# HGRN heads 2 to 7 projected in pairs of 128-column units by seven block products, with the lower bound of the forget gate applied on ScalarE

## The chip, the cores and the metric

The kernel runs on one core of one Trainium2 chip, in one launch. The metric is the device time of one execution in microseconds (us), the median of several. A core has five engines, each with its own in-order queue: TensorE (PE, with its weight loads as PEld), VectorE (DVE), ScalarE (ACT), GpSimd (POOL) and SyncE (SP), which here issues nearly all of the transfers. They wait for each other by semaphores only.

## What is computed

Two blocks of a network over 1024 tokens of width 1024, all in float32. The first is an HGRN2 mixer and a squared-ReLU MLP, the second a convolution and retention mixer and another such MLP. The change touches the first mixer alone:

```python
proj = h @ w_in                                   # h = rmsnorm(x): 1024 x 1024, w_in: 1024 x 4096
q, f, i, g = jnp.split(proj, 4, axis=-1)
log_f = jnp.logaddexp(jnp.log(lb), jnp.log1p(-lb) + jax.nn.log_sigmoid(ff))   # f = lb + (1 - lb) sigmoid(ff)
k = (1.0 - lb) * jax.nn.sigmoid(-ff)
qf = jax.nn.silu(q) * (HGRN_HEAD_DIM ** -0.5)
# per head of 128, S_t = diag(f_t) S_{t-1} + k_t v_t^T ; o_t = S_t^T q_t
o = o * lax.rsqrt(jnp.mean(o * o, axis=-1, keepdims=True) + NORM_EPS)
o = o * out_norm * jax.nn.silu(g)
x = x + o @ w_out
```

## The kernel before

Activations lie transposed, 128 features (a tile) by 1024 tokens, and tokens are worked on in two halves of 512. A *unit* is 128 columns of a weight matrix: 8 k-tiles of 128 by 128. A float32 matrix product is made of three passes over rounded parts, high by high, high by low and low by high (lines 955, 956, 957), so that a unit takes 24 matmuls of 512 columns for each half of the tokens (`product`, `tiles`). Units arrive by one 512 KB transfer each into two slots, `w_raw`; GpSimd rounds a unit to its high part and subtracts for its low part (`split_unit`, lines 706 and 710). The four product banks `prod_ps` hold the sums, and VectorE takes each out by a multiplication with the tokens' inverse norm (lines 1811 and 1979).

The first mixer has three units a head, for the value, the forget gate and the query: units 0 to 23 for heads 0 to 7 (`U_IN1`), then eight units of the output gate (`U_G1`). Iteration n of `hgrn_iteration` projects head n, while the scores of head n - 1 are built and head n - 2 is finished. The scores of a head are built in levels L0 to L7. In each, TensorE makes a small product into one of two side banks (`level`, lines 1008 and 1096), VectorE multiplies keys and queries by decays (`grow`, lines 1921 and 1931) and puts the scores of the level into place (lines 1941 and 1953), and ScalarE gathers the operand of the next level into `hgrn_mixed` (`gather`, lines 2896 and 2897). A level thus waits for the gather of the one before (`level_mixed`) and for its side bank to be emptied (`side_taken`); L0 waits for `qk_ready`, which VectorE gives after it has multiplied the second half of the query by its sigmoid (`second(5)`, line 1989). The finishing steps are turns of v and k, products of keys and values, a chain of seven state updates on VectorE (`states`, lines 2016 and 2020), the outputs, a norm, and a turn back. On TensorE these steps stand at fixed places between product groups, by two lists: `mids` (in the middle of a product of 24 matmuls) and `ends` (after it). The order of every engine's work is that of the code; nothing is scheduled at build time.

The forget gate takes two sigmoids on ScalarE (lines 2948 and 2949) and two passes on VectorE (lines 2063 and 2064), which apply the lower bound `lb`.

The second block's input projection (`U_PAIRED` to `U_OUT2`) works differently: two units at once, as 256 columns (`paired`). Of the eight k-tiles the upper four are multiplied plainly (12 matmuls for each unit and half). For the lower four, the 2 by 2 blocks of the weights (two columns of units by two halves of the k-tiles) and of the operand (two halves of k-tiles by two halves of the tokens) go through Winograd's scheme of seven block products in place of eight, 6 matmuls each. It needs sums of weight blocks (made and split on GpSimd, rounded on ScalarE, `split_paired`), sums T1 to T4 of operand blocks, which are made once, four copies of partial sums out of the banks by ScalarE (`in_copy`), and a few additions on VectorE (lines 1787 and 1797).

## Time and profile before

| | |
|---|---|
| median of 3 runs | 2268.04 us (2267.93 to 2269.16) |
| the profiled execution | 2269.89 us, of which the span is 2268.1 us |
| busy share of the span | PE 99%, PEld 83%, DVE 72%, ACT 40%, POOL 53% |
| granted TensorE clock | 0.999 of the full clock |

The span runs from the first to the last instruction in the profile. Busy shares are averages over stages with different limits, so each stage has to be looked at by itself: the first mixer's heads lie between about 50 and 450 us of the span. Matmuls are pipelined, and the length given for one covers more than its share of the array; the distance from one start to the next tells what a matmul costs.

### The profile page before, as it was taken

What the parts mean: (1) busy time and instruction counts of PE and PEld (TensorE: products, weight loads), DVE (VectorE), ACT (ScalarE), POOL (GpSimd) and SP (SyncE); (2) the same over time, 40 slices, a digit from 0 to 9 for tenths busy, and PEclk for the clock granted to TensorE, in tenths of its full rate; (3) what the DMA queues carried; (4) which work ended last, traced back from release to release, by engine and by line L of the source; (5) the groups of instructions that cost most, each with busy time, mean ns of one, the idle gap of its engine ahead of it and who ended that gap; (6) DMA issues with size and microseconds to landing.
All of it is one profiled execution on the core that took longest, in us unless ns stands there. A gap on an engine that the chain in (4) does not pass through costs nothing.

```text
span 2268.1 us, 32503 instructions
## 1 busy us (share of the span) xinstructions
PE 2255.4 (99%) x10798; PEld 1886.9 (83%) x10798; DVE 1639.1 (72%) x2304; ACT 898.2 (40%) x1467; POOL 1202.4 (53%) x1357
## 2 busy tenths in 40 slices
PE   9999999999999999999999999999999999999998
PEld 7888888888888888888888888888888888888887
DVE  7666666856778778776666777666787787787766
ACT  5233333324535434443432224322453454344433
POOL 4332323234566566656546665764556665666562
PEclk9999999999999999999999999999999999999999
DMA  4101110124264555455313211112335545554553
GB/s 158 38 29 38 29 37 28 38 75 148 93 210 147 181 185 200 140 195 187 112 56 113 73 38 38 56 56 93 130 131 186 208 143 185 185 190 146 198 197 140
DMA packets 59722, 273.82 MB, mean 121 GB/s; under 512 B 7152, under 2 KB 10352, under 8 KB 41712
## 3 DMA queue, kind: packets, MB, share of 16 engines
q1 hardware_dynamic: 58512, 269.99, 34.8%
q10 hardware_dynamic: 1120, 2.65, 0.3%
q8 instruction: 54, 0.88, 0.2%
q14 instruction: 36, 0.29, 0.0%
HBM read 210.75 MB, written 61.87 MB: 120 GB/s over the span
## 4 chain that ended last, share of the span: by engine, by line
PE 93%; DVE 3%; DVEq 1%; POOL 1%; ACT 1%; DMA 1%; issue 0%; SPq 0%; POOLq 0%; ACTq 0%
PE prod_ps L955 10%; PE prod_ps L957 10%; PE prod_ps L956 10%; PE prod_ps L1221 8%; PE prod_ps L1223 8%; PE prod_ps L1222 8%; PE side_ps L1221 7%; PE side_ps L1223 7%; PE side_ps L1222 7%; PE side_ps L1096 2%; PE side_ps L1008 2%; PE prod_ps L1647 2%; PE prod_ps L1649 2%; PE prod_ps L1648 2%; PE prod_ps L1635 2%; PE prod_ps L1637 2%
## 5 line engine op out<-in xcount | busy, mean ns | idle before, releaser
L955 PE MATMUL prod_ps<-operand_hi,w_hi 128*128 128x512 f32 x984 | 393.0, 399 | 2.5 <-DVE operand_lo L1824 1.6
L957 PE MATMUL prod_ps<-operand_hi,w_lo 128*128 128x512 f32 x984 | 384.5, 391 | 0.0
L956 PE MATMUL prod_ps<-operand_lo,w_hi 128*128 128x512 f32 x984 | 383.5, 390 | 0.0
L706 POOL CAST w_hi<-w_raw 128x1024 fp32r<-128x1024 f32 x59 | 64.8, 1099 | 467.0 <-PE prod_ps L957 409.4
L751 POOL TENSOR_TENSOR w_lo<-w_raw,w_hi 128x256 fp32r<-128x256 f32 x168 | 155.4, 944 | 128.3 <-ACT w_hi L3045 127.6
L710 POOL TENSOR_TENSOR w_lo<-w_raw,w_hi 128x256 fp32r<-128x256 f32 x236 | 216.7, 948 | 4.7
L955 PEld LDWEIGHTS prod_ps<-operand_hi,w_hi 128*128 128x128 f32 x984 | 185.1, 188 | 39.8 <-DVE operand_lo L1824 2.1
L957 PEld LDWEIGHTS prod_ps<-operand_hi,w_lo 128*128 128x128 f32 x984 | 184.8, 188 | 40.1
L956 PEld LDWEIGHTS prod_ps<-operand_lo,w_hi 128*128 128x128 f32 x984 | 185.2, 188 | 35.7
L751 POOL TENSOR_TENSOR w_lo<-w_s,w_hi 128x256 fp32r<-128x256 f32 x168 | 129.1, 772 | 141.9 <-ACT w_more_hi L3053 116.5
L2256 DVE TENSOR_TENSOR x_res<-prod_ps,x_res 128x512 f32<-128x512 f32 x130 | 89.0, 684 | 95.0 <-PE prod_ps L1223 95.0
L3045 ACT ACTIVATE w_hi<-w_raw 128x512 fp32r<-128x512 f32 x114 | 71.1, 628 | 190.4 <-PE side_ps L1223 78.7
L2256 DVE TENSOR_TENSOR x_res<-side_ps,x_res 128x512 f32<-128x512 f32 x182 | 122.4, 683 | 27.4 <-PE side_ps L1223 23.3
L3049 ACT ACTIVATE w_hi<-w_s 128x512 fp32r<-128x512 f32 x114 | 72.0, 631 | 162.6 <-DVE w_s L2140 162.6
L751 POOL TENSOR_TENSOR w_s_lo<-w_s,w_more_hi 128x256 fp32r<-128x256 f32 x168 | 123.8, 758 | 0.0
L2241 DVE TENSOR_TENSOR wino_lo<-wino,wino_hi 128x1024 fp32r<-128x1024 f32 x78 | 110.5, 1429 | 11.4 <-ACT wino_hi L3116 9.3
L3053 ACT ACTIVATE w_more_hi<-w_s 128x512 fp32r<-128x512 f32 x114 | 71.9, 633 | 86.7 <-DVE w_s L2150 86.7
L1931 DVE TENSOR_TENSOR hgrn_kq<-hgrn_kq,hgrn_decay 128x1024 f32<-128x1024 f32 x48 | 59.3, 1235 | 50.8 <-PE side_ps L1096 49.1
L2896 ACT ACTIVATE hgrn_mixed<-hgrn_kq 128x256 f32<-128x256 f32 x56 | 23.8, 425 | 170.3 <-DVE hgrn_kq L1931 126.1
L751 POOL TENSOR_TENSOR w_a_lo<-w_raw,w_more_hi 128x256 fp32r<-128x256 f32 x84 | 69.4, 826 | 37.3 <-ACT w_more_hi L3056 37.3
L2140 DVE TENSOR_TENSOR w_s<-w_s,w_raw 128x256 f32<-128x256 f32 x114 | 78.2, 686 | 8.5
L3116 ACT ACTIVATE wino_hi<-wino 128x1024 fp32r<-128x1024 f32 x78 | 80.9, 1055 | 4.6 <-DVE wino L2245 2.9
(450 smaller groups left out, 6336.8 us busy)
## 6 DMA issues: line engine op xcount, KB each, us to landing
w_raw<-stream SPq DMA_DIRECT2D x202, 512.0 KB, 3.7
x_park<-x_res SPq DMA_DIRECT2D x45, 1024.0 KB, 8.3
x_res<-x_park SPq DMA_DIRECT2D x45, 1024.0 KB, 6.8
swapped<-op_park SPq DMA_DIRECT2D x39, 1024.0 KB, 5.1
op_park<-swapped SPq DMA_DIRECT2D x6, 1024.0 KB, 7.9
x_in<-x_t SPq DMA_DIRECT2D x16, 256.0 KB, 5.6
x_res<-x_t SPq DMA_DIRECT2D x8, 512.0 KB, 4.6
end_park<-x_res SPq DMA_DIRECT2D x4, 1024.0 KB, 4.3
```

The source lines that it names most:

```text
L710: low = nc.gpsimd.tensor_tensor(w_lo[:, slot, ks], w_raw[:, slot, ks], w_hi[:, slot, ks].bitcast(F32), ALU.subtract)
L751: return nc.gpsimd.tensor_tensor(dst, src, high.bitcast(F32), ALU.subtract)
L955: nc.tensor.matmul(into, w_h, a_h, start=(k == 0), stop=False)
L956: nc.tensor.matmul(into, w_h, a_l, start=False, stop=False)
L957: last = nc.tensor.matmul(into, w_l, a_h, start=False, stop=(k == KT - 1))
L1221: nc.tensor.matmul(into, w_h, a_h, start=first and kk == 0, stop=False, skip_group_check=not first)
L1222: nc.tensor.matmul(into, w_h, a_l, start=False, stop=False, skip_group_check=not first)
L1223: mm = nc.tensor.matmul(into, w_l, a_h, start=False, stop=kk == 1, skip_group_check=not first)
L2140: nc.vector.tensor_tensor(made[:, 2:4], made[:, 0:2], raw[:, 0:2], ALU.subtract).then_inc(w_sum, 1)
L2241: nc.vector.tensor_tensor(op_lo[op][:], src, op_hi[op][:].bitcast(F32), ALU.subtract).then_inc(s_ready, 1)
L2256: nc.vector.tensor_tensor(x_res[:, m, tokens(half)], src, x_res[:, m, tokens(half)], ALU.add).then_inc(down_taken, 1)
L3116: nc.scalar.activation(op_hi[op][:], src, ACT.Copy).then_inc(s_high, 1)
```

## The change

Units 0 to 5 (heads 0 and 1) stay as they were. Units 6 to 23, those of heads 2 to 7, become nine pairs that go through `paired`, which both stages now share by a record of their tiles and semaphores (`PairedStage`, `in1` and `in2`). In TensorE's code `paired` is the function printed above with `in_prod`, `in_copied`, `in_parts`, `PAIR_BANKS` and the like read from that record; `reordered` is -1 for `in1`, so that its last pair has the order of the others. Two heads are three pairs, and the `mids` and `ends` of two iterations are spread over the places between the product groups of three pairs (`hgrn_steps`, `two_heads`), with other lists for even and for odd heads. The loops over heads are written out.

The sums T1 to T4 are made from x in iteration 1 by ScalarE (`first_operands`, `in1_high`) and VectorE (`in1_combine`, `in1_low`). T4 takes the place of tiles 0 and 1 of the second half of the operand, which the output gate's units need; they are made again from a second load of x at the end (`x_12`, `high_12`, `low_12`). VectorE's copies of product banks become additions to ScalarE's copies for three of the four halves of a pair (`got`). The lower bound is now applied by an Identity activation in `f_sigmoids`; the key's factor goes into the query's, which `second` applies by two operations of 256 elements where there was one of 512. The host lays the weights of such a pair out as a pair's blocks (`pair_columns`).

```diff
...
+            load_units(2, U_G1 + 2)
+            sp.wait_ge(in1.prod, 7 * (IN1_PAIRS - 1) + 2)
+            for m in range(2):
+                sp.dma_start(x_12[:, m], x_t[m, :, HALF:S]).then_inc(x_12_back, 16)
+            load_units(U_G1 + 2, U_OUT1)
...
-            split_units(4, U_OUT1 + 2)
+            split_units(4, U_PAIRED1)
+            for j in range(IN1_PAIRS):
+                split_paired(in1, j)
+            split_units(U_G1, U_OUT1 + 2)
...
+                if n >= HEADS1 or n < 2:
+                    mids = [turn_v_and_last_level, turn_k, kv_then_second_level, lambda: newer_level(3), None,
+                            lambda: newer_level(6)]
+                    ends = [lambda: newer_level(0), lambda: newer_level(1), None, out_then_fourth_level,
+                            lambda: newer_level(5), back]
+                elif n % 2 == 0:
+                    mids = [turn_v_and_last_level, turn_k, chunk_kv, None, lambda: newer_level(4), lambda: newer_level(5)]
+                    ends = [lambda: newer_level(0), lambda: newer_level(1), lambda: newer_level(2), third_level_then_out,
+                            None, sixth_level_then_back]
+                else:
+                    mids = [None, lambda: newer_level(0), kv_then_second_level, lambda: newer_level(3), None, None]
+                    ends = [turn_v_and_last_level, keys_then_first_level, None, out_then_fourth_level,
+                            lambda: newer_level(5), sixth_level_then_back]
+                return mids, ends
...
+            def two_heads(n):
+                steps = [hgrn_steps(n + k, k) for k in range(2)]
+                mids, ends = steps[0][0] + steps[1][0], steps[0][1] + steps[1][1]
+                for p in range(3):
+                    m0, m1, m2, m3 = mids[4 * p:4 * p + 4]
+                    e0, e1, e2, e3 = ends[4 * p:4 * p + 4]
+                    paired(in1, (3 * n - U_PAIRED1) // 2 + p,
+                           {"P2": m0, "c11": e0, "P6": m1, "c12": e1, "P7": m2, "c22": e2, "P4": m3, "c21": e3})
...
-            with pe.Fori(2, HEADS1 // 2) as i:
-                hgrn_iteration(i * 2, 0, i=i)
-                hgrn_iteration(i * 2 + 1, 1, i=i)
+            hgrn_iteration(1, 1)
+            for n in range(2, HEADS1, 2):
+                two_heads(n)
...
+            def first_two(s, j):
+                dve.wait_ge(s.copied, 4 * j + 3)
+                nc.vector.tensor_tensor(s.c[2][:], s.c[2][:], s.c[1][:], ALU.add)
...
-                    nc.vector.tensor_tensor(in_c[2][:], in_c[2][:], in_c[1][:], ALU.add)
+                    if s is in2:
+                        first_two(s, j)
                     dve.drain()
...
+            dve.drain()
+            nc.vector.tensor_scalar(lb[:, 2], lb[:, 4], float(P) ** -0.5, None, ALU.mult)
...
-                    grow(b, number)
+                    scores_first = number == LEVELS - 2 and b == 1 and 2 <= n < HEADS1
+                    if not scores_first:
+                        grow(b, number)
...
+                    if scores_first:
+                        grow(b, number)
...
                         dve.wait_ge(q_sig, n * 2 + (j - 3))
-                        q = h_part(par, True, j - 4)
-                        last = nc.vector.tensor_tensor(q, q, by_chunk(sig[:, j - 4]), ALU.mult)
+                        if j == 5:
+                            dve.wait_ge(gates, n * 2 + 2)
+                        half = halves_of(u + 2)[j - 4]
+                        q = h_part(par, True, half)
+                        for o in range(2):
+                            last = nc.vector.scalar_tensor_tensor(q[:, :, o], q[:, :, o], lb[:, 2, n:n + 1],
+                                                                  by_chunk(sig[:, half])[:, :, o], ALU.mult, ALU.mult)
...
+                if 2 <= n < HEADS1:
+                    level(par, LEVELS - 1)
+                    group(0)
+                    newer_level(0)
+                    if par:
+                        group(1)
+                        newer_level(1)
+                    else:
+                        first_pair_of(u)
+                        newer_level(1)
+                        group(1)
+                    states()
+                    newer_level(2)
+                    group(2)
+                    newer_level(3)
+                    if par:
+                        first_pair_of(u + 1)
+                    group(3)
+                    newer_level(4)
+                    norm_factor(n - 1)
+                    group(4)
+                    newer_level(5)
+                    normed(n)
+                    if not par:
+                        first_pair_of(u + 2)
+                    newer_level(6)
+                    second(4)
+                    if n == HEADS1 - 1:
+                        low_12()
+                    group(5)
+                    second(5)
+                    return
+                if older:
+                    level(par, LEVELS - 1)
+                if n == HEADS1 + 1:
...
+            def in1_combine(op, m, half, other):
+                if op == T1:
+                    dve.wait_ge(in1.scaled, 2)
+                for kk in range(2):
+                    last = nc.vector.scalar_tensor_tensor(
+                        in1.raw[op][:, kk], x_in[:, x_in_at[m + kk], tokens(half)], gain[:, G_MIX1, m + kk:m + kk + 1],
+                        in1.raw[other][:, kk], ALU.mult, ALU.subtract)
+                last.then_inc(in1.t_made, 1)
+            def in1_low(op, n):
+                dve.wait_ge(in1.t_high, n)
+                nc.vector.tensor_tensor(in1.lo[op][:], in1.raw[op][:], in1.hi[op][:].bitcast(F32), ALU.subtract
+                                        ).then_inc(in1.t_ready, 1)
+            def low_12():
+                dve.wait_ge(high_12_back, 2)
+                for m in range(2):
+                    nc.vector.scalar_tensor_tensor(
+                        lo[0][:, m, HALF:S], x_12[:, m], gain[:, G_MIX1, m:m + 1],
+                        hi[0][:, m, HALF:S].bitcast(F32), ALU.mult, ALU.subtract).then_inc(b12_back, 1)
             hgrn_iteration(0, 0)
             load_masks()
-            for n in range(1, 4):
+            for n in range(1, HEADS1):
                 hgrn_iteration(n, n % 2)
...
+                    act.wait_ge(s.t_ready, 4)
+                nc.scalar.activation(s.c[c][:], prod_ps[:, s.banks[j][name]], ACT.Copy).then_inc(s.copied, 1)
...
+            def f_sigmoids(n, part):
+                unit, par = 3 * n + 1, n % 2
+                half = halves_of(unit)[part]
+                act.wait_ge(*written(unit, half))
+                f = h_part(par, False, half)
+                kept = h_d[0][:, tokens(half)]
+                nc.scalar.activation(by_chunk(kept), f, ACT.Sigmoid)
+                nc.scalar.activation(f, f, ACT.Sigmoid, scale=-1.0)
+                act.drain()
+                nc.scalar.activation(kept, kept, ACT.Identity, bias=lb[:, 3, n:n + 1], scale=lb[:, 4, n:n + 1]
+                                     ).then_inc(gates, 1)
...
+            def high_12():
+                act.wait_ge(x_12_back, 32)
+                act.wait_ge(prod, 2 * U_G1 - 2)
+                for m in range(2):
+                    nc.scalar.activation(hi[0][:, m, HALF:S], x_12[:, m], ACT.Copy, scale=gain[:, G_MIX1, m:m + 1]
+                                         ).then_inc(high_12_back, 1)
...
+            def even_iteration(n, j):
+                copy_p1(in1, j)
+                if n > 2:
+                    q_sigmoid(n - 1, 1)
+                copy_p5(in1, j)
+                take_v(n)
+                if n == 2:
+                    in_high_more(in1, j)
+                in_high_raw(in1, j + 1)
+                newer_gather(n, 1)
+                copy_u2(in1, j)
+                take_k(n)
+                in_high_s12(in1, j + 1)
+                copy_u3(in1, j)
+                newer_gather(n, 2)
+                newer_gather(n, 3)
+                in_high_more(in1, j + 1)
+                f_sigmoids(n, 0)
+                newer_gather(n, 4)
+                copy_p1(in1, j + 1)
+                f_sigmoids(n, 1)
+                take_o(n)
+                copy_p5(in1, j + 1)
+                newer_gather(n, 5)
+                root(n, one_norm)
+                in_high_raw(in1, j + 2)
+                q_sigmoid(n, 0)
+                copy_u2(in1, j + 1)
+                newer_gather(n, 6)
+                in_high_s12(in1, j + 2)
+                take_back(n)
+                newer_gather(n, LEVELS - 1)
+                copy_u3(in1, j + 1)
+            def odd_iteration(n, j):
+                take_v(n)
+                q_sigmoid(n - 1, 1)
+                in_high_more(in1, j)
+                newer_gather(n, 1)
+                take_k(n)
+                copy_p1(in1, j)
+                newer_gather(n, 2)
+                copy_p5(in1, j)
+                newer_gather(n, 3)
+                in_high_raw(in1, j + 1)
+                copy_u2(in1, j)
+                f_sigmoids(n, 0)
+                newer_gather(n, 4)
+                in_high_s12(in1, j + 1)
+                f_sigmoids(n, 1)
+                take_o(n)
+                newer_gather(n, 5)
+                copy_u3(in1, j)
+                root(n, one_norm)
+                q_sigmoid(n, 0)
+                newer_gather(n, 6)
+                in_high_more(in1, j + 1)
+                if n == HEADS1 - 1:
+                    high_12()
+                newer_gather(n, LEVELS - 1)
...
+    def pair_columns(blocks, first, end):
+        for n in range(first, end, 2):
+            columns = np.concatenate([w[:, col:col + P] for w, _, col in blocks[n:n + 2]], axis=1)
+            blocks[n:n + 2] = [pair_unit(columns, 0, 0), upper_unit(columns, X_WINO * P, 0)]
...
```

On TensorE the seam between an even and the following odd head shows what is moved. `hgrn_v_t` is the turn of v of the older head, the first `hgrn_mixed` product is its level L7, `hgrn_kq` by itself is L0 of the newer head (the wait with `qk_ready`), then come the turn of k (`level_fed`) and L1 (`hgrn_mixed` again). Before:

```order
L1014 MATMUL side_ps<-ident,hgrn_v_t_77 128x128 [waits evac,side_taken_even]
L1014 MATMUL side_ps<-ident,hgrn_v_t_77 128x128 x7
L1096 MATMUL side_ps<-hgrn_kq_79,hgrn_mixed 128x128 [waits side_taken_odd,level_mixed]
...
L1008 MATMUL side_ps<-hgrn_kq_78 128x128 [waits side_taken_even,qk_ready]
...
L1014 MATMUL side_ps<-ident,hgrn_kq_79 128x128 [waits side_taken_odd,level_fed]
...
L1096 MATMUL side_ps<-hgrn_kq_78,hgrn_mixed 128x128 [waits side_taken_even,level_mixed]
```

Twelve product matmuls stand in each of the three gaps between L7, L0, the turn of k and L1. The same place in the change, with the last block product of the pair (its weights are `in_more_hi` and `in_a_lo`) and the plain product behind it:

```order
L1108 MATMUL side_ps<-ident,hgrn_v_t_77 128x128 [waits evac,side_taken_even]
L1108 MATMUL side_ps<-ident,hgrn_v_t_77 128x128 x7
L1189 MATMUL side_ps<-hgrn_kq_79,hgrn_mixed 128x128 [waits side_taken_odd,level_mixed]
...
L1328 MATMUL prod_ps<-operand_hi,in_more_hi 128x512 [waits in1_copied]
...
L1102 MATMUL side_ps<-hgrn_kq_78 128x128 [waits side_taken_even,qk_ready]
...
L1108 MATMUL side_ps<-ident,hgrn_kq_79 128x128 [waits side_taken_odd,level_fed]
L1189 MATMUL side_ps<-hgrn_kq_78,hgrn_mixed 128x128 [waits side_taken_even,level_mixed]
```

L0 now stands six matmuls behind L7, and between L0 and L1 stand twelve and the turn of k, where there were twenty-four and the turn of k.

On VectorE the same seam before, from the query's second half on (`sig`), through the older head's L7 (`hgrn_decay_88`) and the newer head's L0 (`hgrn_f`) to the first copy of a product bank:

```order
L1979 TENSOR_TENSOR hgrn_kq_79<-prod_ps,inv_rms 128x2x2x128 [waits prod]
L1989 TENSOR_TENSOR hgrn_kq_79<-hgrn_kq_79,sig 128x2x2x128 [waits q_sig]
...
L1931 TENSOR_TENSOR hgrn_kq_78<-hgrn_kq_78,hgrn_decay_88 128x2x8x64 [waits side_done]
L1932 TENSOR_TENSOR hgrn_decay_89<-hgrn_decay_88 128x8
L1953 COPY_PREDICATED hgrn_scores_80<-masks,side_ps 128x4x64 x2
...
L1921 TENSOR_TENSOR hgrn_kq_79<-hgrn_kq_79,hgrn_f 128x4x2x128 [waits side_done]
L1941 TENSOR_TENSOR hgrn_scores_81<-side_ps,ident 128x1024
...
L1811 TENSOR_TENSOR hgrn_v_t_76<-prod_ps,inv_rms 128x512 [waits prod]
```

The same seam in the change:

```order
L1930 TENSOR_TENSOR in_c_215<-prod_ps,in_c_215 128x512 [waits in1_prod]
L2131 TENSOR_TENSOR hgrn_kq_78<-in_c_215,inv_rms 128x2x2x128
L2145 SCALAR_TENSOR_TENSOR hgrn_kq_78<-hgrn_kq_78,lb,sig 128x2x128 [waits gates,q_sig]
L2145 SCALAR_TENSOR_TENSOR hgrn_kq_78<-hgrn_kq_78,lb,sig 128x2x128
L2076 TENSOR_TENSOR hgrn_kq_79<-hgrn_kq_79,hgrn_decay_88 128x2x8x64 [waits side_done]
L2077 TENSOR_TENSOR hgrn_decay_89<-hgrn_decay_88 128x8
L2100 COPY_PREDICATED hgrn_scores_81<-masks,side_ps 128x4x64 x2
L1930 TENSOR_TENSOR in_c_216<-prod_ps,in_c_216 128x512 [waits in1_prod,in1_copied]
L1954 TENSOR_TENSOR hgrn_v_t_77<-in_c_216,inv_rms 128x512
L2066 TENSOR_TENSOR hgrn_kq_78<-hgrn_kq_78,hgrn_f 128x4x2x128 [waits side_done]
L2088 TENSOR_TENSOR hgrn_scores_80<-side_ps,ident 128x1024
```

The taking of the first half of v, now two operations, has moved between L7 and L0, and the query's product is two operations.

## Rows read from the trace of the kernel before

**Rows 1.** The page, part 4: the chain that ended last, shares of the span.

```profile
PE 93%; DVE 3%; DVEq 1%; POOL 1%; ACT 1%; DMA 1%; issue 0%; SPq 0%; POOLq 0%; ACTq 0%
```

**Rows 2.** Busy time by window, L0 to next L0: start:end, length, each engine's us.

```profile
190.18:238.71 48.53, 48.53 (x285) 42.39 (x285) 32.34 (x51) 16.34 (x28) 13.39 (x15) 1.00 0.12 34
```

**Rows 3.** Waits, 50 to 450 us, those of TensorE: us, times, longest.

```profile
PE side_ps L1008 <- DVE hgrn_kq L1989: 0.2, 1, 0.2
```

**Rows 4.** Timeline of TensorE's queue: start, length, engine, line, operation.

```profile
41.12 0.39 PE L955 MATMUL prod_ps<-operand_hi,w_hi 128*128 128x512 f32 x1
...
49.96 0.39 PE L955 MATMUL prod_ps<-operand_hi,w_hi 128*128 128x512 f32 x1
...
59.16 0.48 PE L955 MATMUL prod_ps<-operand_hi,w_hi 128*128 128x512 f32 x1
59.48 0.40 PE L956 MATMUL prod_ps<-operand_lo,w_hi 128*128 128x512 f32 x1
```

**Rows 5.** Groups, TensorE, 1290 to 1530 us (second block's pairs): busy, mean ns, idle before.

```profile
L1635 PE MATMUL prod_ps<-in_t_hi,in_more_hi 128*128 128x512 f32 x40 | 16.2, 406 | 0.0
```

**Rows 6.** Groups, DVE, 50 to 440 us: the two passes of the lower bound.

```profile
L2063 DVE TENSOR_SCALAR hgrn_f<-hgrn_f,lb 128x1024 f32<-128x1024 f32 x7 | 5.6, 804 | 0.0
L2064 DVE TENSOR_SCALAR hgrn_kq<-hgrn_kq,lb 128x1024 f32<-128x1024 f32 x7 | 5.2, 746 | 0.0
```

**Rows 7.** Groups, DVE, 1330 to 1480 us, the second block's pairs.

```profile
L1787 DVE TENSOR_TENSOR in_c<-prod_ps,in_c 128x512 f32<-128x512 f32 x19 | 13.1, 687 | 16.0 <-PE prod_ps L1649 14.2 <-PE prod_ps L1637 1.3 <-issue 0.2
L1797 DVE TENSOR_TENSOR in_c<-in_c,in_c 128x512 f32<-128x512 f32 x6 | 6.6, 1098 | 0.1
L1899 DVE TENSOR_TENSOR o_keep<-o_keep,tok_rms 128x1024 f32<-128x1024 f32 x2 | 3.2, 1612 | 0.1
```

**Rows 8.** Timeline of ACT: a query sigmoid, a taking of v.

```profile
184.60 0.63 ACT L2942 ACTIVATE sig<-hgrn_kq 128x512 f32<-128x512 f32 x1 [0.67 <-DVE hgrn_kq L1979]
186.56 1.02 ACT L2908 ACTIVATE hgrn_v<-side_ps 128x1024 f32<-128x1024 f32 x1 [1.32 <-PE side_ps L1014]
```

**Rows 9.** Timeline of GpSimd: the split of one unit.

```profile
149.86 1.04 POOL L706 CAST w_hi<-w_raw 128x1024 fp32r<-128x1024 f32 x1 [11.48 <-PE prod_ps L957]
150.97 4.11 POOL L710 TENSOR_TENSOR w_lo<-w_raw,w_hi 128x256 fp32r<-128x256 f32 x4
```

**Rows 10.** Chain over 90 to 240 us: small products of TensorE.

```profile
141.64 1.78 PE side_ps L1008 x16
...
186.52 0.89 PE side_ps L1096 x8
```

**Rows 11.** One line, DVE: duration ns, min, median and max.

```profile
L1989 DVE TENSOR_TENSOR hgrn_kq<-hgrn_kq,sig x16: 691/1227/1258, 47.1 to 380.1; 128x512 f32<-128x512 f32 x16
```

**Rows 12.** Timeline of DVE over one head: L0, L1, the states, L2, L7.

```profile
143.47 1.23 DVE L1921 TENSOR_TENSOR hgrn_kq<-hgrn_kq,hgrn_f 128x1024 f32<-128x1024 f32 x1 [2.14 <-PE side_ps L1008]
144.61 1.22 DVE L1941 TENSOR_TENSOR hgrn_scores<-side_ps,ident 128x1024 f32<-128x1024 f32 x1
...
150.63 1.34 DVE L1931 TENSOR_TENSOR hgrn_kq<-hgrn_kq,hgrn_f 128x1024 f32<-128x1024 f32 x1 [4.02 <-PE side_ps L1096]
...
154.61 0.69 DVE L1811 TENSOR_TENSOR hgrn_v_t<-prod_ps,inv_rms 128x512 f32<-128x512 f32 x1
...
158.16 1.23 DVE L1931 TENSOR_TENSOR hgrn_kq<-hgrn_kq,hgrn_decay 128x1024 f32<-128x1024 f32 x1
...
187.45 1.22 DVE L1931 TENSOR_TENSOR hgrn_kq<-hgrn_kq,hgrn_decay 128x1024 f32<-128x1024 f32 x1 [0.95 <-PE side_ps L1096]
...
188.82 0.78 DVE L1953 COPY_PREDICATED hgrn_scores<-masks,side_ps 128x256 f32<-128x256 uint8 x2
```

**Rows 13.** Timeline of ACT: the two instructions of a gather.

```profile
159.42 0.42 ACT L2896 ACTIVATE hgrn_mixed<-hgrn_kq 128x256 f32<-128x256 f32 x1 [6.65 <-DVE hgrn_kq L1931]
159.74 0.41 ACT L2897 ACTIVATE hgrn_mixed<-hgrn_kq 128x256 f32<-128x256 f32 x1
```

**Rows 14.** Timeline of DVE: an operation of eight elements on the lower bound.

```profile
37.20 0.61 DVE L1855 TENSOR_SCALAR lb<-lb 128x8 f32<-128x8 f32 x1
```

More of the change, by code:

```diff
@@ L31 @@
 from contextlib import ExitStack
+from dataclasses import dataclass
 import numpy as np
@@ new lines, in first_iteration, with first_operands @@
+            def first_iteration():
+                for part in range(NH):
+                    f_sigmoids(0, part)
+                for part in range(NH):
+                    q_sigmoid(0, part)
+            def first_operands():
+                for op, half in ((T1, 0), (T3, 1)):
+                    for m in range(2):
+                        last = nc.scalar.activation(in1.raw[op][:, m], x_in[:, x_in_at[m], tokens(half)], ACT.Copy,
+                                                    scale=gain[:, G_MIX1, m:m + 1])
+                    last.then_inc(in1.scaled, 1)
```

806 lines of the change are left out of this document (446 added, 360 removed).

## The prediction

> **What bounds the kernel now.** I read the chain of waits first, then one head's busy times, TensorE's waits, and its queue instruction by instruction. The chain is 93% TensorE [rows 1]. From one head's L0 to the next 48.53 us pass, and TensorE is busy in all of them, at the full granted clock (1.00, the level of 2.4 GHz), while VectorE works 32.34 us, ScalarE 16.34 and GpSimd 13.39 [rows 2]. Over all heads TensorE waits for VectorE once, for 0.2 us, at L0 of head 0 [rows 3]. So in this stage time is the number of TensorE instructions, as long as no other engine's chain becomes longer than the work that lies between its ends. Forty starts of product matmuls, from 41.12 to 49.96, are 8.84/39 = 0.2267 us apart; behind a group of small products the first distance is 0.32 (59.16 to 59.48), so each return costs 0.09 more [rows 4].
>
> **What is removed.** A pair has 4 plain groups of 12 and 7 block products of 6, 90 matmuls where two units had 96. Nine pairs: 54 x 0.2267 = 12.24 us. The small products remain; they stand in 18 groups for two heads where there were 20, so 6 returns less over three times two heads, 6 x 0.09 = 0.5 us. Gross 12.8 us, 4.26 for two heads.
>
> That the pairs themselves run without gaps is seen in the second block: the idle time in front of their block products is 0.0, their mean 406 ns, as of the other matmuls [rows 5]. There, though, no L0 to L7 stand between them.
>
> **What is added, engine by engine.** For two heads VectorE has 2 x 32.34 = 64.7 us; the lower bound's passes go, 2 x (0.80 + 0.75) = 3.1 [rows 6]; nine additions to banks at 0.69 and three sums at 1.10 come, 9.5 [rows 7]: 71 of some 92.8 us. ScalarE has 32.7; 12 copies, nine roundings of 512 and three of 256, and four Identity operations come, at most 28 x 0.63 = 17.6 [rows 8]: 50. In its new order no table load stands next to Identity. GpSimd's splits of six units, 26.8, become, for three pairs, three times 15 subtractions or additions and two half casts, at 1.03 (4.11/4) and 0.52 a piece [rows 9] at most 50. No engine is full; what decides is order and latency.
>
> In iteration 1 eight combinations of T and four low parts come on VectorE, which then has neither states nor a norm. I count them as hidden behind TensorE's six products there. The cover ends at S1 x T1 of the first pair, 6 matmuls behind unit 5; if the operand is late there, it costs up to 2 us, once. The second load of x waits for the second product of the last pair, and its two tiles are needed some 60 matmuls, 13.6 us, and half a gate unit later; SP's load of unit 26 behind it isn't wanted before. Nothing.
>
> **The seam between an even and the following odd head** is the tightest place. Times from the end of the turn of v, as durations give them.
> TensorE: L7 takes 0.89 [rows 10], the block product 6 x 0.2267 + 0.09 = 1.45, so L0 could begin at 2.34.
> ScalarE's order has the taking of v ahead of the query's second sigmoid: 0.04 + 1.02 + 0.63 = 1.69 [rows 8].
> VectorE then multiplies the query, two operations of 256 elements. No row shows them; the operation of 512 took 0.69 to 1.26 [rows 11]. I take 0.8, as the lower with one more start. L0 begins at about 2.55, 0.2 late.
> The Trainium skill (VectorE: DVE Perf Modes, "The TRN2 errata") counts an operation of two float32 inputs as (elements + 151) cycles of 0.96 GHz; it gives the 0.69 of the row for 512, and twice 0.42 for the two of 256; the sum by it would be 0.1 us higher in all.
> VectorE's next work is L7 of the older head, 187.45 to 189.60, 2.15 [rows 12]; then the taking of v, 0.69 + 0.69 and a drain of 0.1; then L0: 1.14 to the second operation's start and 1.22 for it [rows 12]. That is 2.5 + 0.1 + 2.15 + 1.5 + 2.36 = 8.6, and L1 needs the side bank which that last operation empties. TensorE would be at L1 after L0's 1.78 [rows 10], twelve matmuls and a return (2.81) and the turn of k (0.78, an estimate as 7/8 of 0.89): 2.34 + 1.78 + 2.81 + 0.78 = 7.7. So 0.9 us are lost here for two heads. At best (0.69 for the query, no drains seen) 0.6. At worst the query takes 1.26, and three operations with two inputs from SBUF are stretched as in the second block, where the norm's product took 1.61 [rows 7] against 1.22 for a multiplication of its size here [rows 12], 0.39, 0.4 and 0.39 more: 0.9 + 0.5 + 1.2 = 2.6. I take 1.0.
>
> **L2 to L3.** In an odd head the product of keys and values stands right in front of L2, so behind it VectorE has the states and L2's multiplication, and ScalarE a gather, before L3. Before, the product of v's second half and the states took 154.61 to 158.16; without that product's 0.61 it is 2.94; 1.23 follow [rows 12] and 0.73 for the gather [rows 13]: 4.9, with starts 5.05. TensorE has L2 (0.89), eighteen matmuls and a return (4.17): 5.06. Nothing is left over: 0, or 0.4 where the multiplication is stretched. In an even head twelve matmuls lie between the product and L2, but VectorE comes from L1 (150.63 to 154.61, 3.98), takes a half in two operations (1.5) and makes the states: 3.98 + 1.5 + 2.94 + 1.23 + 0.73 + 0.1 = 10.5 behind L1. TensorE needs 1.45 for a block product, 1.56 for keys and values (7/8 of L0's 1.78, an estimate), 2.81, 0.89 and 4.17, 10.9. Slack 0.4; if three of these are stretched by 0.4, 0.8 lost. Together I take 0.2 (0 to 1.2).
>
> **The sum.** For two heads 1.2 lost (0.6 to 3.8), three times 3.6 (1.8 to 11.4). Behind the last pair unit 24 is split only when the pair's sixth count of products is over, 1.04 + 4.11 [rows 9] = 5.15, and TensorE has twelve matmuls, L6 and a turn, 2.81 + 0.89 + 0.89 = 4.6: 0.6, or nothing at GpSimd's mean of 13.39/3 = 4.5 a unit [rows 2]; I take 0.3. At the start one more operation on eight elements stands ahead of the first norm, at most 0.6 [rows 14], partly behind the early product; the two passes of 0.80 and 0.75 that held head 0's query leave, and ScalarE's two Identities come: 0.2 (-0.3 to 0.6). The profiled execution had 2269.89 us, span 2268.10; 2269.89 - 12.8 + 3.6 + 0.3 + 0.2 = 2261.2. The median of the runs is 1.85 below the profiled execution, so 2259.4 for it. At the ends of all bounds: 2268.04 - 12.8 + 1.8 - 0.3 = 2256.7 and 2268.04 - 12.8 + 11.4 + 0.6 + 0.6 = 2267.8.
>
> **Rivals.** *All hidden.* TensorE has waited for almost nothing in either stage [rows 3, 5], and the small differences above are of the size of what I can't see. Then 2268.04 - 12.8 = 2255.2. Against it: the chain at the seam is long by 0.6 even with the best durations.
>
> *Stretched VectorE.* GpSimd is busy up to 50 of 93 us instead of 27 of 97, and its subtractions of S3, S4 and A22 begin just when ScalarE has rounded them, behind the query's sigmoid at the seam. The rows show operations with two SBUF inputs at 1.61 for 1.22 and, of one line, at 1.23 in the median with 0.69 at best [rows 7, 11, 12]. Everything at the upper bounds is 11.4: 2267 to 2268, no change that can be told. For it the median; against it that the stretch holds only where both run, and that additions from a product bank stay at 0.69 [rows 7]. The Trainium skill (GPSIMD Engine Reference, "Key points") says that GpSimd shares its SBUF interfaces with VectorE and collides with operations of two SBUF inputs; by that rule, which 1.61 for 1.22 agrees with, this case would be met at every subtraction.
>
> *VectorE becomes the bound.* With stretched products its two-head sum is 71 + 16 x 0.39 for growing keys + 14 x 0.4 for other products = 83. It idles 16.2 us of a head now [rows 2], always behind a product of TensorE. If half of these waits stay, because each level must go through three engines, 83 + 16.2 = 99.2 against 97.06: 2.1 slower for two heads, 2268.04 + 6.4 = 2274. It decides from 14 us of kept waits on. Against it: places between levels are six to eighteen matmuls of other work, in which those waits are not on the path.
>
> *It doesn't remove what it says.* Were block products of 128 by 512 slower at changing banks, time would stay at 2268; rows 5 speak against it.
>
> **How the numbers follow.** The forecast, some 1 to 2 us lost for two heads (2258 to 2262.5), 0.50; all hidden 0.22; stretched VectorE (2263 to 2268.5) 0.18; VectorE as the bound 0.06; nothing removed 0.04. Of no change I speak within 0.2%, 4.5 us, about what a measurement can tell; it begins at 2263.5. Faster: 0.50 + 0.22 + 0.05 = 0.77; within: 0.13 + 0.04 = 0.17; slower 0.06. For eight in ten the range takes in all hidden and most of the stretched case: 2255.2 to 2266.5.
>
> **What would show it.** Right: two heads in about 94 us where they took 97.06; TensorE's waits at L0 and L1 of odd heads, on ScalarE's sigmoid, the query's product and the score product of L0, 0.5 to 2 us a time, and hardly any in even heads; 54 product matmuls less; TensorE's clock at 1.00. Wrong: waits at copies or parts of weights, which I counted as ready; a first pair that waits for T1; levels of even heads that wait for `hgrn_mixed`; or VectorE busy over 80 us in two heads.

## The result and the profile after

The changed kernel takes 2276.24 us (median of 7 runs, 2274.93 to 2278.37), the kernel before 2268.36 (7 runs on the same chip): ratio 1.0034, 95% interval 1.0022 to 1.0046. It is slower by about 8 us, where 9 less were forecast, and lies outside the range. TensorE does have 54 matmuls less (10744 for 10798); the time went into waits. First the chain of what ended last, which answers to [rows 1]:

```profile
PE 89%; DVE 5%; DVEq 2%; ACT 1%; issue 1%; POOL 0%; SPq 0%; DMA 0%; ACTq 0%; POOLq 0%
```

Four points of TensorE have gone to VectorE and the queues. The windows say how much that is; the columns are those of [rows 2], the first two stretches run from L0 of head 3 to L0 of head 5 and on to that of head 7 (97.06 us each before), and the last two lie behind iteration 1:

```profile
198.41:295.19 96.78, 94.19 (x550) 81.41 (x548) 77.11 (x115) 46.71 (x84) 46.86 (x51) 1.00 0.11 33
295.19:392.86 97.67, 93.31 (x543) 80.33 (x542) 77.45 (x113) 45.14 (x80) 43.72 (x44) 1.00 0.12 35
101.00:103.00 2.00, 2.00 (x10) 1.82 (x10) 1.67 (x5) 0.00 (x0) 2.00 (x4) 0.55 0.00 0
103.00:105.00 2.00, 2.00 (x8) 1.52 (x7) 2.00 (x2) 0.00 (x0) 1.92 (x3) 0.59 0.67 174
```

Two heads took 96.8 and 97.7 us instead of the 94 forecast, VectorE worked 77 us in them instead of 71, and in the two stretches of 2 us behind iteration 1 the mean granted clock was 0.55 and 0.59: TensorE ran at the lower level (1.2 GHz) for most of them. TensorE's waits from 30 to 470 us, which answer to [rows 3] (us in total, times, longest):

```profile
PE side_ps L1189 <- DVE hgrn_scores L2088: 4.6, 3, 1.5
PE side_ps L1102 <- ACT hgrn_v L3176: 2.3, 1, 2.3
PE side_ps L1189 <- ACT hgrn_mixed L3165: 2.3, 1, 2.3
PE side_ps L1102 <- DVE hgrn_kq L2145: 1.9, 3, 0.6
PE side_ps L1108 <- DVE o_keep L2045: 1.9, 4, 0.7
PE side_ps L1128 <- DVEq L1990: 1.2, 1, 1.2
PE prod_ps L1049 <- POOL w_lo L801: 1.2, 1, 1.2
```

In the order of the rows these are L1 at the three seams between an even and the following odd iteration ("odd heads" in these texts), L0 of head 1, a level of head 0 in iteration 1, L0 at the three seams, four turns back, the norm's sums at the start, and unit 24. A wait costs more than its row says, since the matmuls around it are drawn out too. So I add them up by distances of starts, less the usual distance. TensorE's queue in iteration 1 (columns as in [rows 4]):

```profile
78.68 0.39 PE L1051 MATMUL prod_ps<-operand_hi,w_lo 128*128 128x512 f32 x1
81.36 1.16 PE L1189 MATMUL side_ps<-hgrn_kq,hgrn_mixed 128*128 128x128 f32 x8 [2.29 <-ACT hgrn_mixed L3165]
...
97.11 0.39 PE L1342 MATMUL prod_ps<-operand_hi,w_lo 128*128 128x512 f32 x1
99.85 2.51 PE L1102 MATMUL side_ps<-hgrn_kq 128*128 128x128 f32 x16 [2.35 <-ACT hgrn_v L3176]
102.02 0.77 PE L1328 MATMUL prod_ps<-in_t_hi,w_hi 128*128 128x512 f32 x1
102.59 0.63 PE L1329 MATMUL prod_ps<-in_t_lo,w_hi 128*128 128x512 f32 x1
103.02 0.63 PE L1330 MATMUL prod_ps<-in_t_hi,w_lo 128*128 128x512 f32 x1
103.44 0.63 PE L1328 MATMUL prod_ps<-in_t_hi,w_hi 128*128 128x512 f32 x1
```

2.68 and 2.74 us stand where 0.23 is usual [rows 4]: 2.45 and 2.51 lost. Behind the second, products start 0.43 apart, twice the usual 0.2267; with a longer L0 that is 1.6 more. Iteration 1 thus costs 6.6 us. For two heads the window from 198.41 loses 3.6 against the same two heads without waits (93.20 in order_split_short below): 0.9 at L0, 1.85 at the turn of k and L1, 0.7 at the turn back, 0.15 at L3. The window from 295.19 loses 5.5: the same, 1.4 more at unit 24 and its turn back, and about 0.5 at the other turns back.

What holds TensorE at 81.36 is seen in ScalarE's queue (the number in brackets is the idle time ahead, and what ended it):

```profile
77.71 0.63 ACT L3210 ACTIVATE hgrn_f<-hgrn_kq 128x512 f32<-128x512 f32 x1 [4.78 <-DVE hgrn_kq L2131]
78.25 0.62 ACT L3211 ACTIVATE hgrn_kq<-hgrn_kq 128x512 f32<-128x512 f32 x1
78.93 0.81 ACT L3213 ACTIVATE hgrn_f<-hgrn_f,lb 128x512 f32<-128x512 f32 x1
79.65 1.04 ACT L3221 ACTIVATE in_t_hi<-in_t 128x1024 fp32r<-128x1024 f32 x1
80.60 0.40 ACT L3164 ACTIVATE hgrn_mixed<-hgrn_kq 128x256 f32<-128x256 f32 x1
80.90 0.40 ACT L3165 ACTIVATE hgrn_mixed<-hgrn_kq 128x256 f32<-128x256 f32 x1
```

The gather's operand was there at 75.92 (VectorE's L2076 began at 74.16 and took 1.76). ScalarE sat idle 4.78 us, waiting for the forget gate's second half, with the gather behind it, and then did that half and the rounding of T3 first. Now the seam, the query's sigmoid on ScalarE first and VectorE's queue around it second:

```profile
245.72 0.63 ACT L3202 ACTIVATE sig<-hgrn_kq 128x512 f32<-128x512 f32 x1 [0.24 <-DVE hgrn_kq L2131]
```

```profile
239.88 1.80 DVE L2076 TENSOR_TENSOR hgrn_kq<-hgrn_kq,hgrn_decay 128x1024 f32<-128x1024 f32 x1
241.60 0.70 DVE L2077 TENSOR_TENSOR hgrn_decay<-hgrn_decay 128x16 f32<-128x16 f32 x1
242.44 1.70 DVE L2145 SCALAR_TENSOR_TENSOR hgrn_kq<-hgrn_kq,lb,sig 128x256 f32<-128x256 f32 x2
244.21 0.69 DVE L1930 TENSOR_TENSOR in_c<-prod_ps,in_c 128x512 f32<-128x512 f32 x1
244.99 0.69 DVE L2131 TENSOR_TENSOR hgrn_kq<-in_c,inv_rms 128x512 f32<-128x512 f32 x1
246.38 0.88 DVE L2145 SCALAR_TENSOR_TENSOR hgrn_kq<-hgrn_kq,lb,sig 128x256 f32<-128x256 f32 x2 [0.70 <-ACT sig L3202]
247.36 1.57 DVE L2076 TENSOR_TENSOR hgrn_kq<-hgrn_kq,hgrn_decay 128x1024 f32<-128x1024 f32 x1
...
253.08 1.22 DVE L2088 TENSOR_TENSOR hgrn_scores<-side_ps,ident 128x1024 f32<-128x1024 f32 x1
```

VectorE has no idle time ahead of 245.7: it is late, and the sigmoid waits 0.24 us for it. Its products of two SBUF operands took 1.57 and 1.80 us, where such a growth took 1.22 to 1.34 in [rows 12], and one of 16 elements 0.70 (0.17 at 182 us of the kernel before).

### The profile page after: what moved, and what is told of

Same layout as the page of the kernel before. It is cut to its first block, busy times and chain, and to the rows that moved or that the text cites. A ratio compares the mean times of both kernels' runs of the same rounds, so it can differ in the third digit from the quotient of the medians.

```text
span 2275.1 us, 32482 instructions
## 1 busy us (share of the span) xinstructions
PE 2247.9 (99%) x10744; PEld 1877.9 (83%) x10744; DVE 1686.3 (74%) x2355; ACT 951.3 (42%) x1565; POOL 1263.8 (56%) x1420
## 4 chain that ended last, share of the span: by engine, by line
PE 89%; DVE 5%; DVEq 2%; ACT 1%; issue 1%; POOL 0%; SPq 0%; DMA 0%; ACTq 0%; POOLq 0%
PE prod_ps L1463 8%; PE prod_ps L1464 8%; PE prod_ps L1465 8%; PE side_ps L1464 7%; PE side_ps L1465 7%; PE side_ps L1463 7%; PE prod_ps L1049 6%; PE prod_ps L1051 6%; PE prod_ps L1050 6%; PE prod_ps L1340 3%; PE prod_ps L1342 3%; PE prod_ps L1341 3%; PE prod_ps L1330 2%; PE prod_ps L1328 2%; PE prod_ps L1329 2%; PE side_ps L1189 2%
## 5 line engine op out<-in xcount | busy, mean ns | idle before, releaser
L1049 PE MATMUL prod_ps<-operand_hi,w_hi 128*128 128x512 f32 x696 | 274.9, 395 | 3.4 <-POOL w_lo L801 1.5
L1051 PE MATMUL prod_ps<-operand_hi,w_lo 128*128 128x512 f32 x696 | 271.4, 390 | 0.0
L1050 PE MATMUL prod_ps<-operand_lo,w_hi 128*128 128x512 f32 x696 | 271.0, 389 | 0.0
L842 POOL TENSOR_TENSOR w_lo<-w_raw,w_hi 128x256 fp32r<-128x256 f32 x168 | 155.1, 943 | 129.4 <-ACT w_hi L3399 128.9
L797 POOL CAST w_hi<-w_raw 128x1024 fp32r<-128x1024 f32 x41 | 44.9, 1095 | 269.7 <-PE prod_ps L1051 168.6
L801 POOL TENSOR_TENSOR w_lo<-w_raw,w_hi 128x256 fp32r<-128x256 f32 x164 | 157.2, 990 | 3.3
L1049 PEld LDWEIGHTS prod_ps<-operand_hi,w_hi 128*128 128x128 f32 x696 | 130.7, 188 | 31.5 <-DVE operand_lo L1968 2.3
L1051 PEld LDWEIGHTS prod_ps<-operand_hi,w_lo 128*128 128x128 f32 x696 | 130.6, 188 | 27.8
L1050 PEld LDWEIGHTS prod_ps<-operand_lo,w_hi 128*128 128x128 f32 x696 | 130.8, 188 | 26.1
L1340 PE MATMUL prod_ps<-operand_hi,w_hi 128*128 128x512 f32 x320 | 128.0, 400 | 0.0
L1342 PE MATMUL prod_ps<-operand_hi,w_lo 128*128 128x512 f32 x320 | 125.2, 391 | 0.0
L1341 PE MATMUL prod_ps<-operand_lo,w_hi 128*128 128x512 f32 x320 | 124.7, 390 | 0.0
L2076 DVE TENSOR_TENSOR hgrn_kq<-hgrn_kq,hgrn_decay 128x1024 f32<-128x1024 f32 x48 | 67.9, 1415 | 22.6 <-PE side_ps L1189 20.7
```

The lines of the kernel that those rows point to most:

```text
L801: low = nc.gpsimd.tensor_tensor(w_lo[:, slot, ks], w_raw[:, slot, ks], w_hi[:, slot, ks].bitcast(F32), ALU.subtract)
L842: return nc.gpsimd.tensor_tensor(dst, src, high.bitcast(F32), ALU.subtract)
L1049: nc.tensor.matmul(into, w_h, a_h, start=(k == 0), stop=False)
L1050: nc.tensor.matmul(into, w_h, a_l, start=False, stop=False)
L1051: last = nc.tensor.matmul(into, w_l, a_h, start=False, stop=(k == KT - 1))
L1340: nc.tensor.matmul(into, w_h, a_h, start=first, stop=False, skip_group_check=not start)
```

## The experiments

Two theories. **Q** (queue order): the losses come from places in in-order queues where ready work stands behind work that isn't. **S** (stretch): they come from VectorE's operations, lengthened while GpSimd works. All runs were timed against the kernel before on the same chip (its medians there are 2268.05 to 2268.82).

**iter1_act_order.** On ScalarE in iteration 1:

```diff
-                f_sigmoids(1, 1)
                 in1_high(T3, 2)
                 newer_gather(1, 5)
+                f_sigmoids(1, 1)
...
                 newer_gather(1, LEVELS - 1)
+                take_v(2)
                 q_sigmoid(1, 1)
...
```

> Theory Q (queue order): in iteration 1 ScalarE's queue holds instructions that are ready behind others that are not: the gather for level L5 behind the second half of the forget gate, and the taking of v of head 0 behind the rounding of T4 and two copies. Moving both forward removes TensorE's waits of 2.29 and 2.35 us there and with them the fall of the granted clock behind them (about 1.9 us more); L0 of head 1 then still waits some 0.8 us for the query's product: 2276.2 - 5.7 = 2270.5. Theory S (VectorE stretched by GpSimd): VectorE, with the T sums in its queue, is what is late in iteration 1; the waits then come back at L0 on the query's product, and the time stays above 2274.

2272.82 us, ratio 1.0017 [1.0007, 1.0027]. Both long waits are gone, and the clock stayed up behind iteration 1. (The profiled execution took 2275.61 and had it at the lower level at the start, from 36 to 43 us.) Some came back: L0 of head 1 0.7, the turn of k 0.6, L1 0.3 and L3 0.6. The first row holds L0 of the three seams too:

```profile
PE side_ps L1102 <- DVE hgrn_kq L2145: 2.6, 4, 0.7
PE side_ps L1189 <- ACT hgrn_mixed L3165: 0.9, 2, 0.6
PE side_ps L1108 <- DVE hgrn_scores L2100: 0.6, 1, 0.6
```

All but L1 stood behind VectorE, which still had two low parts of T ahead of the query's product; the gather of L1 stood behind a rounding on ScalarE that waited until 106.10 for a transfer. Q for 3.4 of 5.7 us.

**level0_first.** On VectorE, odd heads:

```diff
                     level(par, LEVELS - 1)
+                    if par:
+                        newer_level(0)
                     group(0)
-                    newer_level(0)
+                    if not par:
+                        newer_level(0)
```

> In odd heads VectorE builds L0 ahead of the taking of the first half of v (two operations of 0.69 us and a drain). Theory Q: TensorE's wait at L1 of odd heads, 3 x 1.5 us, falls to about 0.1 each, and nothing else is late, since the bank of that half is wanted much later: 2276.2 - 4.2 = 2272.0. Theory S: VectorE has no slack in this stretch, so that the delay appears again at L1's gather, at the taking of v or at L2: above 2275.

2271.67 us, ratio 1.0009 [0.9999, 1.0019]. L1 of odd heads waits no more. The rows of the turns back, of L0 at the seams and of unit 24 stay; in iteration 1 the clock fell behind the first long wait here, and `hgrn_v` was waited for 0.8 us where it was 2.3:

```profile
PE side_ps L1189 <- ACT hgrn_mixed L3168: 2.9, 2, 2.3
PE side_ps L1108 <- DVE o_keep L2045: 1.9, 4, 0.7
PE side_ps L1102 <- DVE hgrn_kq L2145: 1.9, 3, 0.6
PE prod_ps L1049 <- POOL w_lo L801: 1.2, 1, 1.2
PE side_ps L1102 <- ACT hgrn_v L3179: 0.8, 1, 0.8
```

Q: 4.6 us came back from one place.

**short_lows.** On GpSimd, in the first mixer's pairs (the same cut in `upper`). Most low parts of these weights stay unmade, so that it is a probe and no version to use:

```diff
+                    if s is in1 and short:
+                        dst, src, high = dst[:, :, 0:2], src[:, :, 0:2], high[:, :, 0:2]
...
```

> Leaves out of the first mixer's pairs nearly all of GpSimd's subtractions for low parts (7 of 11 a pair are cut to 2 columns), so that GpSimd works about 27 of 97 us for two heads instead of 47. Theory S: VectorE's operations with two SBUF inputs go back from 1.4 to 1.8 us to about 1.23 us, VectorE's busy time for two heads from 77 to about 72 us; the waits at L0, at the norm and half of that at L1 go, about 2.5 us for two heads: 2276.2 - 7.5 = 2268.7. Theory Q: VectorE's durations don't decide; only the order does: above 2274.

2270.26 us, ratio 1.0008 [0.9998, 1.0018]: 6.0 us less. The window of two heads:

```profile
194.16:289.50 95.34, 93.50 (x549) 81.36 (x548) 71.47 (x114) 46.89 (x84) 34.99 (x51) 1.00 0.11 34
```

VectorE is at 71.5 us, the sum forecast. Waits at turns back fall from 1.9 to 0.4 us, at L0 of the seams from 1.9 to 0.8, the one for `hgrn_v` goes; L1's three stay at 1.56 each. TensorE waited for no part of a pair's weights in either run, so this went through VectorE. S holds too: the theories share the loss.

**bound_on_dve.** The lower bound back on VectorE, the pairs kept:

```diff
                     newer_level(5)
+                    bound()
                     normed(n)
...
```

> The lower bound goes back to VectorE (two passes of 0.80 and 0.75 us a head between L5 and the norm, the query's product one operation), the pairs stay. Theory Q: the two passes stand right in front of the norm's product, for which the turn back waits already, and of the query's product at the seam: 1.5 us later at two places for each head, less the 0.4 us that the query's product gets shorter: up to 2 us a two heads more, 2276.2 + 5 = 2281. Theory S: VectorE is nearly full, 3.1 us a two heads more: 2285. If the Identity activations or the split of the query's product were what costs time, it would be faster: 2272.

2292.57 us, ratio 1.0102 [1.0085, 1.0118]; 16 more than the changed kernel, above both expectations. Most of it is one wait, the turn back for the norm's product, which was 1.9 us in the changed kernel:

```profile
PE side_ps L1108 <- DVE o_keep L2045: 13.7, 6, 2.8
```

Behind three of these six waits (2.6, 2.8 and 2.6 us, at 143, 346 and 397 us) the granted clock fell to the lower level for 3.4 us each; neither expectation had that.

**bound_only_before.** The kernel before with the bound alone moved (the query's product is in two operations with it, and the loops are written out):

```diff
+                    nc.scalar.activation(kept, kept, ACT.Identity, bias=lb[:, 3, n:n + 1], scale=lb[:, 4, n:n + 1]
...
-                    nc.vector.tensor_scalar(h_d[0][:], h_d[0][:], lb[:, 4, at], lb[:, 3, at], ALU.mult, ALU.add)
```

> The kernel before with the second part of the change alone: the lower bound by ScalarE's Identity, the query's product in two operations, loops of VectorE and ScalarE written out, no pairs. If the bound's two passes were on no path there: 2268.0, no difference. If the drain and the Identity activations make L0 or the gathers late: up to 0.8 us a head, 2274.

2268.47 us, ratio 0.9999 [0.9989, 1.0008]: no difference. The second part of the change is worth nothing by itself. Beside the pairs, with the passes in front of the norm's product, it is worth about 16 us; no run had them at another place.

**order_all.** Both first edits, and three more of order:

```diff
-            split_units(U_G1, U_OUT1 + 2)
+            split_unit(U_G1, 0, (in1.prod, 7 * (IN1_PAIRS - 1) + 4))
+            split_unit(U_G1 + 1, 1)
+            split_units(U_G1 + 2, U_OUT1 + 2)
...
-                if n == 1:
-                    in1_low(T3, 3)
                 second(5)
-                if n == 1:
-                    in1_low(T4, 4)
...
+                    if n == 2:
+                        in1_low(T3, 3)
+                        in1_low(T4, 4)
...
-                in_high_raw(in1, j + 1)
                 newer_gather(n, 1)
+                in_high_raw(in1, j + 1)
```

> The changed kernel with five changes of order alone: the gather of L5 and the taking of v forward on ScalarE in iteration 1 (measured apart: 3.4 us), L0 ahead of the first half of v on VectorE in odd heads (4.6 us), the low parts of T3 and T4 behind L0 instead of ahead of the query's product (of the 2.1 us that were left at L0, the turn of k and L1 of head 1, about 1.9), the gather of L1 ahead of the rounding of the next pair's weights in even heads (0.5), unit 24 split as soon as the last pair no longer needs its slot, instead of behind the pair (0.8). Theory Q: 2276.2 - 11.2 = 2265.0. Theory S: VectorE is late in each of these places by its durations, so that a good part of the waits returns: 2268 or more.

2267.06 us, ratio 0.9993 [0.9983, 1.0003]: 9.2 us less than the changed kernel. Unit 24 waits no more. T4's low part now came too late: the third copy of the first pair, which goes into T4's place, held S3 for 1.4 us, and L3 behind it waited 1.0:

```profile
PE prod_ps L1330 <- ACT in_c L3121: 1.4, 1, 1.4
PE side_ps L1191 <- ACT hgrn_mixed L3169: 1.0, 1, 1.0
```

**order_and_decay.** Products of decays behind what is waited for:

```diff
                     newer_level(5)
                     normed(n)
+                    decay(5)
...
                     second(5)
+                    decay(6)
```

> As the run order_all, and the product of decays of L5 stands behind the norm's product, that of L6 behind the query's, 0.7 us each. Theory Q: the waits at L0 of odd heads (3 x 0.65) and at the turn back of even heads (0.43, 0.43, 0.70) go: 3.3 us less, 2261.7. Theory S: the operations stretch further where they now meet GpSimd: at most 1 us less, 2264.

2266.22 us, ratio 0.9991 [0.9981, 1.0001]: 0.8 of 3.3 us. The turns back wait no more. L0 still does (0.5 to 0.6), and L1 now waits 0.8, since the product of decays that L7 needs now stands between the query's product and L7 on VectorE. The size is what S expected, but S spoke of longer operations, and this wait came by the order.

**order_decay_short.** The same with the cut subtractions:

> As the run order_and_decay, with 7 of GpSimd's 11 subtractions for low parts a pair cut to 2 columns (this leaves out most low parts of the weights of these pairs). Theory Q: what the stretched operations cost is by then hidden, no change: 2261.5. Theory S: they still cost 1 us for two heads: 2258.5.

2261.16 us, ratio 0.9964 [0.995, 0.9978]: 5.1 less than order_and_decay, more than either expected. (Q's 2261.5 is met only because that run had stayed 4.5 above what Q expected of it.) The same operations in the two runs, L6's growth and a product of 8 elements, first with GpSimd's subtractions and then cut:

```profile
233.77 1.79 DVE L2082 TENSOR_TENSOR hgrn_kq<-hgrn_kq,hgrn_decay 128x1024 f32<-128x1024 f32 x1
242.72 0.70 DVE L2066 TENSOR_TENSOR hgrn_decay<-hgrn_decay 128x8 f32<-128x8 f32 x1
```

```profile
231.00 1.21 DVE L2085 TENSOR_TENSOR hgrn_kq<-hgrn_kq,hgrn_decay 128x1024 f32<-128x1024 f32 x1
240.14 0.15 DVE L2069 TENSOR_TENSOR hgrn_decay<-hgrn_decay 128x8 f32<-128x8 f32 x1
```

In the first run GpSimd was at work beside both:

```profile
232.71 1.77 POOL L917 TENSOR_TENSOR w_lo<-w_raw,w_hi 128x256 fp32r<-128x256 f32 x2
234.43 1.72 POOL L940 TENSOR_TENSOR in_s<-w_raw 128x256 f32<-128x256 f32 x1
...
241.68 1.72 POOL L910 TENSOR_TENSOR in_a_lo<-w_raw,in_more_hi 128x256 fp32r<-128x256 f32 x1
```

Both sides lengthen: GpSimd's subtraction took 1.72 where its shortest take 0.72. The Trainium skill (SBUF — State Buffer, "SBUF: two separate sides") says that the port pair the two engines share is an exclusive lock, held for a whole instruction, and that operations of VectorE with two SBUF inputs take it. The traces agree: the operation of 8 elements loses 0.55 us, as much as the long one (0.58), and ends when GpSimd's subtraction does (243.42 and 243.40); in the second run a subtraction cut to 2 columns for each of two k-tiles took 1.18 us beside L7's growth and ended with it (240.28 and 240.22), where two others took 0.36 together. A share of bandwidth would grow with the size.

**order_split_l0.** From order_all on, with four edits at once: L0 by halves of the query, decays of L5 and L7 put off, T4 ahead of T3, states and L2 ahead of v's second half in even heads:

```diff
-                        pe.wait_ge(qk_ready, h + 1)
-                        blocks_128(pair, lambda c: h_block(b, False, c), lambda c: h_block(b, True, c))
+                        for part, half in enumerate(halves_of(3 * h + 2)):
+                            pe.wait_ge(qk_ready, 2 * h + part + 1)
+                            for c in range(half * NB // 2, (half + 1) * NB // 2):
+                                mm = nc.tensor.matmul(side_ps[:, pair, c * BLK:(c + 1) * BLK], h_block(b, False, c),
                                                      h_block(b, True, c), start=True, stop=True)
...
```

> As the run order_all, and: T4 is rounded ahead of the query's second sigmoid and its low part made ahead of that of T3, so that the third copy of the first pair and with it S3 no longer wait (1.4 us); in even heads the states and L2 stand ahead of the second half of v (1.0 us at L3 of the first pair); the products of decays of L5 and L7 stand behind the norm's product and behind L0 (1.6 us at the turns back); L0 begins with the half of the query that is ready, the other half has 0.9 us more (4 waits, 2.2 us). Theory Q: all of it goes, 2267.1 - 6.2 = 2260.9. Theory S: VectorE's stretched operations leave the waits where they are or move them: 2264.

2261.89 us, ratio 0.9971 [0.996, 0.9983]: the version that beats both kernels, 14.4 us below the changed one, and nearer to Q's number. What is left over for TensorE:

```profile
PE side_ps L1195 <- DVE hgrn_scores L2098: 1.8, 3, 0.6
PE side_ps L1181 <- DVE hgrn_kq L2155: 0.9, 3, 0.4
PE side_ps L1110 <- DVE hgrn_scores L2110: 0.9, 1, 0.9
```

**order_split_short.** The same with the cut subtractions:

> As the run order_split_l0, with 7 of GpSimd's 11 subtractions for low parts a pair cut to 2 columns (most low parts of these weights are left out). Theory Q: slack now covers the stretched operations, so their going brings nothing: 2260.9. Theory S: 1 us for two heads still hangs on them: 2258. If it came out at 2255.2, all losses would be found.

2257.4 us, ratio 0.9947 [0.9932, 0.9963]: 4.5 us still hang on the stretched operations, where the same cut was worth 6.0 in the changed kernel and 5.1 in order_and_decay. Two heads, twice:

```profile
187.90:281.10 93.20, 93.20 (x550) 81.50 (x549) 71.95 (x114) 46.91 (x84) 31.52 (x51) 1.00 0.11 35
281.10:373.29 92.19, 92.08 (x543) 80.19 (x542) 73.11 (x113) 45.13 (x80) 31.68 (x44) 1.00 0.13 41
```

TensorE is busy all through the first, and what is left above the prediction's 2255.2 for "all hidden" is 2.2 us.

## Why the prediction was wrong

**Gross saving: right.** 12.8 us, 4.26 for two heads. Without waits two heads take 93.20 and 92.19, in the mean 92.7: 4.4 below 97.06. The whole span of order_split_short is 2255.6, 12.5 below the 2268.1 of the kernel before.

**"I count them as hidden behind TensorE's six products there": the step that failed most.** I set the T work against the states and the norm that VectorE does not have in iteration 1, and gave it nothing but a late T1, up to 2 us. It cost 6.6. TensorE waited for no operand of T; what came late stood behind other work in a queue. At 81 it was ScalarE's order and not its amount of work: it idled 4.78 us with the gather queued behind what it waited for. At 100 it was the order and VectorE together: the taking of v stood behind the query's sigmoid, and that waited 4.69 us for VectorE, which was busy 18.9 of the 19.65 us from 82.55 to 102.20, 7.3 of them with T. Of the 2.2 us that came back in iter1_act_order 1.9 stood behind VectorE. The order of both queues was in the changed kernel's code; I did not walk it instruction by instruction as I did the seam. I had also no term for the clock, which fell behind such a wait and took 1.6 of the 6.6.

**The seam: mechanism right, size wrong.** L0 waits for the query's product and L1 for L0's score product, because the first half of v stands between, as derived; level0_first shows the latter. I took 1.0 us for two heads with bounds of 0.6 and 2.6; it was 2.75 (0.9 and 1.85). For L0 I began the chain at the turn of v, as if VectorE were free. It came late out of L6 and the first half of the query. For L1 I had 2.15 for the older head's L7 on VectorE; it took 3.03 (247.36 to 250.39), with a growth of 1.57 and a product of 8 elements of 0.69, and still 3.04 in short_lows. The 0.2 that I derived, by ScalarE's taking of v ahead of the sigmoid, is what is left with the cut subtractions (0.3 in short_lows).

**VectorE 71 us: right with GpSimd's subtractions cut** (71.5 in short_lows, GpSimd at 35 us), 77 with them. I had rows of the stretch, and put them at the upper end; they belonged into the middle, since GpSimd's work goes up from 27 to 47 us for two heads.

**Left out: the turn back behind the norm.** L5, the norm's product and L6 stand in a row on VectorE. That was no wait before [rows 3], and I costed none; 1.9 us by the rows of waits, about 3 by starts. bound_on_dve shows how little room was there.

**Unit 24: 0.3 forecast, 1.2 measured.** The cause was right; the split took 1.17 + 4.77 = 5.94 us, not 5.15 [rows 9]. **L2 to L3** (0.2) was 0.15 in the window from 198.41. **The second load of x** cost nothing, as said. **The start** came 0.5 later in the profile, but among runs with the same start it varies between 50.5 and 53.9 us (the latter with the clock at the lower level, in iter1_act_order), so nothing follows.

**The sum.** 0.5 + 6.6 + some 3.8, 3.6 and 5.5 for the three times two heads is 20.0 lost, where I had 4.1 (3.6, 0.3 and 0.2); less 12.8: 7.2 slower; measured are 7.0 in the spans and 7.9 in the medians.

**The rivals.** Stretched VectorE was the nearest in cause, but its upper end (2268.5) held nothing of iteration 1. VectorE as the bound gave 2274, near the time and still not the cause: it idled 19.7 of 96.8 us. That several of them could come together, I had not counted: slower stood at 6%.

## What to carry to other kernels

Where work is added to an in-order queue, room in the engine's total says nothing: for each thing that the bounding engine waits for, list what stands ahead of it in the queue and when the slowest of that becomes ready, in the transition as carefully as in the steady state. Operations that were seen longer beside another engine's work are to be costed at that length, if the change nearly doubles the other's work (27 to 47 us here). And a level of a chain can be given out in pieces, as L0 by halves of the query; what that is worth by itself no run shows, since order_split_l0 had other edits beside it.

## What the runs showed of the hardware

The granted clock fell behind a single wait of 2.3 us (2.7 from start to start), with TensorE busy at its full pace before it: products then started 0.43 us apart. It did so behind one such wait in each of three runs (at 101 us in the changed kernel, whose earlier equal wait at 81 was followed by none; at 81 in level0_first and short_lows), and behind three of four waits of 2.6 to 2.8 at the turn back in bound_on_dve, so not behind each. At the start it was at the lower level behind a wait of 1.2 in iter1_act_order (36 to 43 us) and bound_on_dve (39 to 42), and not behind the same wait in the changed kernel. An operation of 8 elements on VectorE took 0.70 us beside GpSimd and 0.15 without, and two passes with one SBUF operand 1.05 and 1.09 in bound_on_dve (at 139.54 and 140.51, with GpSimd at work beside both) for 0.80 and 0.75 [rows 6].
